# Hybrid decoder layer on 8 cores: x first and memory tiles later, the norm of x applied after the projection, and half of the weight differences on GpSimd

## The chip, the cores and the metric

The kernel runs on 8 cores of one Trainium2 chip, all with the same program on different tokens. The time is device microseconds of the slowest core. A run of the kernel is one launch; no core exchanges data with another.

## What is computed (the reference, cut)

One layer over 2048 prompt tokens and 8 short sample sequences of 4 tokens, with D_MODEL = 1024, everything in f32:

```python
h = rms_norm(x, pre_g)                       # x * rsqrt(mean(x*x) + eps) * g, per token
z = h @ w_in                                 # 1024 -> 24 tiles of 128 columns
cb, cc, ch, cz, q, k, v, sz, mq, mz = split(z)
u = cc * ch
y_conv = cb * short_conv(u, conv_w) * silu(cz)                 # 3 taps over time, 384 channels
y_swa  = swa_attention(q, k, v, window 128, ALiBi, sinks) * silu(sz)   # 6 heads, 2 kv heads
m = rms_norm(mem, mem_g);  mk = m @ w_mk;  mv = m @ w_mv       # 256 memory rows
y_mem  = mem_attention(mq, mk, mv) * silu(mz)                  # 4 heads
y = concat(y_conv, y_swa, y_mem) @ w_out
out = x + rms_norm(y, post_g)
```

Keys, values, memory keys and values and the last two conv inputs are outputs too.

## The kernel before

Each core has 256 prompt tokens of its own, a halo of 128 tokens in front and 4 sample tokens: 388 columns (`NT`), of which most tiles use 260. Features lie on partitions. Every matrix product is made of three f32r products: a value is split into a high part (`_hi`, a rounding copy) and a low part (`_lo`, the difference), and the program sums hi·hi, hi·lo and lo·hi in PSUM.

The weights come as 36 tiles of 128 x 1024 (512 KB), 28 for the input side and 8 for the output. A tile `n` is loaded into `w_raw[n % 6]` by SyncE's queue (`load_w`), ScalarE makes `w_hi` of it (`w_high`, two halves), and VectorE or GpSimd the difference `w_lo` (`w_low`, `split`), two halves each. `POOL_TILES` are GpSimd's. ScalarE works `HI_LEAD` = 4 tiles ahead of TensorE and the differences `LO_LEAD` = 3 ahead.

`IN_TILES` is the order of the input tiles, and the programs of all engines are loops over it, written by hand: each engine executes in order what its loop emits at each name. MK, MV are the memory keys and values, V0, K0, Q0-2 values, keys and queries, Z the gates, M0-1 the queries into memory, and CC, CH, CZ, CB the four tiles of each third of the convolution. TensorE projects tile after tile (`project_k`, 8 steps of 3 matmuls) into a ring of three PSUM banks `pj`; between tiles stand the pieces of attention in the banks `pa`: `SWA_S`, `SWA_T`, `SWA_V` name after which tile the scores, the transposition of the probabilities and the product with the values of each of two token blocks come (`MEM_S/T/V` and `SAMP_S/T/V` for memory and sample). VectorE's part of that is `swa_max` (scores plus bias, row maximum), `swa_norm`, `swa_pt` (masked copy out of PSUM) and `swa_y32`, ScalarE's `swa_exp`.

Before the first x tile the kernel before does the memory tiles: `m_hi`, `m_lo`, MK0, MK1, the row sums of squares (`mem_sums`), their spread over partitions (`mem_spread`), then the same for x (`token_sums`, `spread`), and with the spread factors h = x * gain * r (`h_32_of`, `h_hi_of`, `h_lo_of`) and MV0, MV1. All TensorE time between them is filled with matmuls on ones (`keep_warm`). Only then V0, K0, Q0 and the rest follow.

SyncE's queue issues all transfers in one fixed order. It waits before some: before the first `bias` for h, before the second for the third `sw_max` (the same buffer), before the sample's caches for the 12th score, and before what is needed at the end (`g_post` ... `res`, then eight stores) for `sw_exp` and for tile MV1. Whatever stands behind such a wait, weight tiles too, is issued later.

## Time and profile before

| | us |
|---|---|
| median of 2 runs (range) | 167.19 (166.43 to 167.94) |
| profiled execution, own time | 166.3 |
| its span, slowest core (core 6) | 164.0 |
| spans of the 8 cores | 158.8 to 164.0 |
| busy PE, DVE, ACT, POOL (core 6) | 146.9, 106.1, 83.9, 41.1 |

The profiled execution's time is 2.3 us above its span: that lies around the first and last instruction. All rows below are of core 6 unless another core is named. PE is TensorE, DVE VectorE, ACT ScalarE, POOL GpSimd, SPq SyncE's queue. A PE that is busy is not a PE at its peak; what counts is where it has gaps.

### The profile page before, as it was taken

The page shows a single profiled execution, that of the slowest core. Times are in us where ns is not written, and L with a number is a line of the kernel's source. Part 1 is how long each engine was busy: PE and PEld are TensorE (multiplying, and loading weights), DVE is VectorE, ACT ScalarE, POOL GpSimd, SP SyncE. Part 2 cuts the span into 40 slices and gives each one's busy share as a digit, 9 for nine tenths or more (in the row PEclk, how much of TensorE's full clock was granted, in tenths as well). Part 3 has the DMA queues.
Part 4 walks back from the last instruction along what each step waited for, and adds up shares of the span by engine and source line. Part 5 has one row for each costly group of instructions (what it writes and reads, how often), then busy time and mean ns, then how long its engine had stood idle before and what let it go on. Part 6 is the DMA issues. An engine that isn't in the chain of part 4 may idle for free.

```text
span 164.0 us, 2925 instructions; the slowest of 8 cores (158.8 to 164.0 us)
## 1 busy us (share of the span) xinstructions
PE 146.9 (90%) x1102; PEld 133.3 (81%) x1102; DVE 106.1 (65%) x237; ACT 83.9 (51%) x213; POOL 41.1 (25%) x46
## 2 busy tenths in 40 slices
PE   7591979799999999679986999999999999999990
PEld 7491979798999999568976798898989997788840
DVE  0573007679981669994999699969965756113393
ACT  3474628327658778714591385376545135202440
POOL 2023745300606070600061051050240601400131
PEclk9997599879999999999999999999999999999999
DMA  4999995183019980990189879899260009600034
GB/s 80 243 226 300 343 317 208 36 207 150 4 39 308 292 321 11 285 389 28 36 246 284 155 165 291 148 315 333 73 214 0 0 0 272 114 5 0 0 132 160
DMA packets 11502, 27.58 MB, mean 168 GB/s; under 512 B 2944, under 2 KB 4672, under 8 KB 11488
## 3 DMA queue, kind: packets, MB, share of 16 engines
q1 hardware_dynamic: 11488, 27.39, 58.4%
q8 instruction: 9, 0.15, 0.3%
q14 instruction: 5, 0.04, 0.1%
HBM read 26.00 MB, written 1.51 MB: 168 GB/s over the span
## 4 chain that ended last, share of the span: by engine, by line
PE 62%; DVE 20%; DMA 7%; issue 3%; ACT 3%; POOL 2%; SPq 2%; POOLq 0%; DVEq 0%; ACTq 0%
PE pj L490 37%; PE pa L490 23%; DMA m_g<-in_mt 7%; DVE w_lo L990 4%; DVE s_sb L1113 3%; DVE prob L1125 3%; DVE prob L1124 2%; DVE sq_rest L1026 2%; DVE pt L1133 1%; PE pa L642 1%; SPq L355 1%; DVE nmmx L1157 1%; DVE pa L1007 1%; POOL o_rstd L448 1%; DVE s_den L1191 1%
## 5 line engine op out<-in xcount | busy, mean ns | idle before, releaser
L490 PE MATMUL pj<-h_hi,w_hi 128*128 128x260 f32 (+2 forms) x192 | 56.4, 294 | 0.3 <-DVE w_lo L990 0.3
L490 PE MATMUL pj<-h_lo,w_hi 128*128 128x260 f32 (+2 forms) x192 | 55.3, 288 | 0.0
L490 PE MATMUL pj<-h_hi,w_lo 128*128 128x260 f32 (+2 forms) x192 | 55.2, 287 | 0.0
L443 POOL TENSOR_TENSOR w_lo<-w_raw,w_hi 128x512 fp32r<-128x512 f32 x18 | 24.6, 1386 | 73.8 <-ACT w_hi L788 73.8
L788 ACT ACTIVATE w_hi<-w_raw 128x512 fp32r<-128x512 f32 x65 | 36.9, 625 | 2.4 <-DMA w_raw<-in_weights 2.4
L490 PEld LDWEIGHTS pj<-h_hi,w_hi 128*128 128x128 f32 x192 | 36.1, 188 | 2.4 <-issue 1.3
L490 PEld LDWEIGHTS pj<-h_hi,w_lo 128*128 128x128 f32 x192 | 36.2, 188 | 0.0
L490 PEld LDWEIGHTS pj<-h_lo,w_hi 128*128 128x128 f32 x192 | 36.1, 188 | 0.0
L990 DVE TENSOR_TENSOR w_lo<-w_raw,w_hi 128x512 fp32r<-128x512 f32 x48 | 32.0, 710 | 2.1 <-ACT w_hi L788 2.0
L490 PE MATMUL pa<-ones 128*128 128x128 f32 x88 | 12.8, 302 | 1.1 <-DVE ones L1255 1.1
L490 PEld LDWEIGHTS pa<-ones 128*128 128x128 f32 x88 | 12.2, 218 | 1.1 <-DVE ones L1255 1.1
L490 PE MATMUL pa<-w_hi,y_hi 128*128 128x512 f32 x32 | 12.6, 393 | 0.0
L490 PE MATMUL pa<-w_lo,y_hi 128*128 128x512 f32 x32 | 12.5, 391 | 0.0
L490 PE MATMUL pa<-w_hi,y_lo 128*128 128x512 f32 x32 | 12.5, 390 | 0.0
L490 PE MATMUL pj<-m_hi,w_hi 128*128 128x256 f32 x16 | 6.0, 372 | 5.3 <-DVE m_lo L1016 5.3
L990 DVE TENSOR_TENSOR w_lo<-late_raw,w_hi 128x512 fp32r<-128x512 f32 x4 | 2.6, 689 | 10.1 <-ACT w_hi L788 10.1
L490 PEld LDWEIGHTS pj<-m_hi,w_hi 128*128 128x128 f32 x16 | 4.1, 258 | 5.6 <-issue 5.6
L788 ACT ACTIVATE w_hi<-late_raw 128x512 fp32r<-128x512 f32 x6 | 3.5, 624 | 10.2 <-DMA late_raw<-in_weights 10.2
L852 ACT ACTIVATE prob<-s_sb,nmx 128x257 f32<-128x257 f32 x12 | 6.0, 499 | 3.2 <-DVE nmx L1113 3.2
L490 PEld LDWEIGHTS pa<-w_hi,y_hi 128*128 128x128 f32 x32 | 6.0, 188 | 1.6 <-issue 0.4
L490 PEld LDWEIGHTS pa<-w_hi,y_lo 128*128 128x128 f32 x32 | 6.0, 188 | 1.3
L490 PEld LDWEIGHTS pa<-w_lo,y_hi 128*128 128x128 f32 x32 | 6.0, 188 | 1.2
(186 smaller groups left out, 241.0 us busy)
## 6 DMA issues: line engine op xcount, KB each, us to landing
w_raw<-in_weights SPq DMA_DIRECT2D x31, 512.0 KB, 8.8
x_t<-in_xt SPq DMA_DIRECT2D x4, 388.0 KB, 11.3
...
late_raw<-in_weights SPq DMA_DIRECT2D x3, 512.0 KB, 8.2
...
m_g<-in_mt SPq DMA_DIRECT2D x1, 512.0 KB, 10.9
g_post<-in_post_g SPq DMA_DIRECT2D x1, 512.0 KB, 10.9
```

The costliest lines, as they stand in the source:

```text
L355: sp.dma_start(w_raw[n][:, part], weights[n][:, part]).then_inc(signal, 16)
L443: pool.tensor_tensor(w_lo[slot][:, part], raw[:, part], w_hi[slot][:, part].bitcast(F32), ALU.subtract).then_inc(pool_split, 1)
L448: pool.tensor_tensor(out, of, neg_half[:, 0:n], ALU.pow).then_inc(signal, 1)
L490: return pe.matmul(out, lhsT, rhs, start=start, stop=stop)
L642: last = pe.transpose(pa[3 + hh][:, (2 * kt + tb) * P:(2 * kt + tb + 1) * P], mprob[:, 2 * hh + tb, kt * P:(kt + 1) * P], ident[:])
L788: return act.activation(out, in_, ACT.Copy, scale=scale)
L852: last = act.activation(prob[:, h, 0:2 * W + 1], s_sb[:, h, 0:2 * W + 1], ACT.Exp, bias=nmx[:, h:h + 1], scale=-1.0, accum_out=den[:, h:h ...
L990: return dve.tensor_tensor(out, whole, high.bitcast(F32), ALU.subtract)
L1026: dve.tensor_tensor(sq_rest[:], sq_rest[:] if i else sq[:, KT // 2, :], sq[:, k % SQ, :], ALU.add).then_inc(rest_added, 1)
L1113: last = dve.tensor_tensor_reduce(out=s_sb[:, h, 0:2 * W], in0=pa[a][:, e * 2 * W:(e + 1) * 2 * W], in1=bias[:, h, :], scale=-1.0, scalar= ...
L1124: need(step(dve.tensor_tensor(prob[:, hs, 0:W], prob[:, hs, 0:W], prob[:, hs, W:2 * W], ALU.add)))
L1125: dve.tensor_tensor(prob[:, hs, 0:W], prob[:, hs, 0:W], rden[:, hs].unsqueeze(2).to_broadcast([P, 2, W]), ALU.mult).then_inc(sw_p, 1)
```

## The change

The order of the tiles becomes V0, K0, Q0-2, Z0-2, M0-1, Z3-4, MK0-1, MV0-1, then the convolution as before. x and the first three weight tiles are loaded first; the memory is one transfer behind weight tile 7. The high and low parts are made of x * gain, without the factor of the norm. The sums of x's squares go through TensorE before Q1 and the spread before Q2 (`X_SUMS`, `X_SPREAD`), with a square root on ScalarE and a reciprocal on VectorE in place of GpSimd's power. The factor r_x is multiplied into the finished tile: in place in its PSUM bank for Q, Z, M and CZ (`norm`), on the way out for K0 and CC (CC by r_x squared, in the convolution's product with CH), after the transposition for V0, and on CZ once more by GpSimd for CB (`conv_scale`). The memory's high parts and squares are made by ScalarE at Z0 to M0 (`M_AT`), its sums go through TensorE after Z3 and its spread after Z4 (`M_COLS`, `M_SPREAD`). GpSimd has every second weight tile from 2 on, the differences of k, and of y in all three branches. The multiplication of the memory probabilities by 1/sum goes from VectorE to ScalarE. The window's attention stands one or two tiles later (`SWA_S/T/V`). Of the warming matmuls only those of `WARM` are left.

In the transfers, the second `bias` moves from ahead of weight tile 17 to ahead of tile 11, and the block of end data and stores moves from ahead of tile 24 to ahead of tile 22; MV1, for which it waits, is now tile 15 in place of 3.

```diff
-IN_TILES = ["MK0", "MK1", "MV0", "MV1", "V0", "K0", "Q0", "Q1", "Q2", "Z0", "Z1", "Z2", "M0", "M1", "Z3", "Z4"]
+IN_TILES = ["V0", "K0", "Q0", "Q1", "Q2", "Z0", "Z1", "Z2", "M0", "M1", "Z3", "Z4", "MK0", "MK1", "MV0", "MV1"]
...
+FIRST_ORDER = [(name, k) for k in range(0, 4) for name in ("V0", "K0")] + [("Q0", k) for k in range(0, 4)]
+FIRST_ORDER += [(name, k) for k in range(4, 8) for name in ("V0", "K0")] + [("Q0", k) for k in range(4, 8)]
+
+WARM = {("V0", 0): 13, ("K0", 0): 3, ("V0", 2): 2, ("Q0", 0): 3}
+
+X_SUMS, X_SPREAD = ("Q1", 0), ("Q2", 0)
+X_PIECES = [(0, 1), (1, 2), (2, 4), (4, 6), (6, 8)]
 
...
-POOL_TILES = [n for n in range(6, N_TILES) if n % 3 == 0]
+MSQ = 8
+POOL_TILES = [n for n in range(2, N_TILES) if n % 2 == 0]
...
-SWA_S, SWA_T, SWA_V = ["Z0", "M1"], ["Z2", "Z4"], ["M0", "CC0"]
+SWA_S, SWA_T, SWA_V = ["Z1", "Z3"], ["M0", "MK0"], ["M1", "MK1"]
 MEM_S, MEM_T, MEM_V = ["CC0", "CC1"], ["CZ0", "CZ1"], ["CB0", "CB1"]
-V_TURN, MK_SPLIT = "Q1", "Q1"
+M_AT = {"Z0": (0, 1), "Z1": (2, 3), "Z2": (4, 5), "M0": (6, 7)}
+V_TURN, M_COLS, M_SPREAD, MK_SPLIT = "Q2", "Z3", "Z4", "MV0"
 SAMP_S, SAMP_T, SAMP_V = "CZ0", "CH1", "CB1"
...
             load_half(0, 0)
-            load_m(0)
+            load_x(0)
             load_half(1, 0)
-            load_m(1)
+            load_x(1)
+            load_x(2)
             load_half(0, 1)
+            load_half(2, 0)
             load_half(1, 1)
-            load_m(2)
-            for i in range(len(X_PIECES)):
-                load_x(i)
-            load_w(2)
+            load_x(3)
+            load_x(4)
+            load_half(2, 1)
+            load_w(3)
             sp.dma_start(ident[:], ident_d).then_inc(ident_loaded, 16)
-            for n in range(3, 8):
+            for n in range(4, 7):
                 load_w(n)
+            sp.wait_ge(h_ready, KT)
+            sp.wait_ge(squares, KT)
+            sp.dma_start(bias[:], bias_d[0]).then_inc(bias_loaded, 16)
             for to, of in ((seen, seen_d), (sink, sinks.to_broadcast([P, NH]))):
                 sp.dma_start(to[:], of).then_inc(swa_loaded, 16)
+            load_w(7)
+            sp.dma_start(m_t[:], mt_d).then_inc(mt_loaded, 16)
             for n in range(8, 11):
                 load_w(n)
-            sp.wait_ge(h_ready, KT)
-            sp.dma_start(bias[:], bias_d[0]).then_inc(bias_loaded, 16)
-            for n in range(11, 15):
+            sp.wait_ge(sw_max, 3)
+            sp.dma_start(bias[:], bias_d[1]).then_inc(bias_loaded, 16)
+            for n in range(11, 14):
                 load_w(n)
             for to, of in ((st_in, state_d), (cwt, cw_d)):
                 sp.dma_start(to[:], of).then_inc(conv_loaded, 16)
-            for n in range(15, 17):
-                load_w(n)
-            sp.wait_ge(sw_max, 3)
-            sp.dma_start(bias[:], bias_d[1]).then_inc(bias_loaded, 16)
-            for n in range(17, 21):
+            for n in range(14, 18):
...
             sp.wait_ge(sw_s, NH * NBLK)
             for to, of in ((kt_s, kt_d), (v_c, cache_v), (mkt_s, mkt_d), (mv_c, cache_mv), (bias_s, bias_s_d),
                            (sink_s, sink_s_d)):
                 sp.dma_start(to[:], of).then_inc(cache_loaded, 16)
-            for n in range(21, 24):
+            for n in range(18, 22):
                 load_w(n)
 
...
+            split(2, [0])
+            add_squares(squares, sq, SQ, range(KT // 2), sq_sum, sq_added)
+            split(2, [1])
+            split(4)
+            split(6)
+            for n, name in enumerate(IN_TILES):
+                if n + LO_LEAD in POOL_TILES and n + LO_LEAD >= 8:
+                    split(n + LO_LEAD)
+                if name == "Z0":
+                    pool.wait_ge(k_hid, 1)
+                    pool.tensor_tensor(k_lo[:], k_sb[:], k_hi[:].bitcast(F32), ALU.subtract).then_inc(k_lowed, 1)
+                    pool.tensor_tensor(r2_x[:], r_x[:], r_x[:], ALU.mult).then_inc(squared, 1)
+                if name == "M0":
+                    add_squares(m_squares, msq, MSQ, range(KT), msq_sum, m_adds)
+                if name == after(M_COLS):
+                    pool.wait_ge(m_means, 1)
+                    power(rstd[:, 4:6], mean[:, 4:6], 2, m_rstds)
+                for i in range(NBLK):
+                    if name == after(SWA_V[i]):
+                        swa_y_lo(i)
+                for p in range(2):
+                    if name == after(MEM_V[p]):
+                        mem_y_lo(p)
+                if name[:2] == "CB":
+                    conv_scale(int(name[2]))
+                if n and IN_TILES[n - 1][:2] == "CB":
+                    conv_y_lo(int(IN_TILES[n - 1][2]))
+            conv_y_lo(2)
+            for n in range(N_IN + LO_LEAD, N_TILES):
+                if n in POOL_TILES:
+                    split(n)
...
+                if name[:2] == "MK":
+                    project_mem_keys(name)
+                elif name[:2] == "MV":
+                    project_mem_values(int(name[2]))
+                else:
+                    for k in range(KT):
+                        if (name, k) == X_SUMS:
+                            token_sums()
+                        if (name, k) == X_SPREAD:
+                            spread()
+                        project_k(name, k)
                 if name == V_TURN:
                     turn_values()
+                if name == M_COLS:
+                    mem_sums()
+                if name == M_SPREAD:
+                    mem_spread()
                 for i in range(NBLK):
...
             def h_hi_of(k):
-                act.wait_ge(h_32s, k + 1)
-                copy(h_hi[:, k, :], (pa[0], pa[2])[k % 2][:, 0:NT]).then_inc(h_his, 1)
+                act.wait_ge(xt_loaded[piece(k)], 16)
+                copy(h_hi[:, k, :], x_t[:, k, :], gain[:, 0, k:k + 1]).then_inc(h_his, 1)
 
...
+            def mem_norm(p):
+                for hh in range(2):
+                    act.wait_ge(mm_rden, 2 * p + hh + 1)
+                    for u in (2 * hh, 2 * hh + 1):
+                        last = copy(mprob[:, u, :], mprob[:, u, :], mrden[:, u:u + 1])
+                    last.then_inc(mm_p, 1)
...
+            def norm(name):
+
+                ps = banks[BANK[name]][:, 0:NOUT]
+                dve.wait_ge(proj_done, AT[name] + 1)
+                dve.wait_ge(kept, 1)
+                if name[0] in "QM":
+                    dve.scalar_tensor_tensor(out=ps, in0=ps, scalar=SCALE, in1=r_x[:, HALO:NT], op0=ALU.mult,
+                                             op1=ALU.mult).then_inc(normed, 1)
+                else:
+                    dve.tensor_tensor(ps, ps, r_x[:, HALO:NT], ALU.mult).then_inc(normed, 1)
...
+                elif name[:2] == "CC":
+                    if j == 0:
+                        dve.wait_ge(squared, 1)
```

Three places, where the order of the instructions shows what the diff does not. SyncE's queue around the second `bias`; `w_raw5` behind it is weight tile 11 in the kernel changed, and tile 17 in the kernel before. Before:

```order
L385 DMA st_in<-in_state 128x6
L385 DMA cwt<-in_conv_w 128x9
L346 DMA w_raw3<-in_weights 128x1024
L346 DMA w_raw4<-in_weights 128x1024
L389 DMA bias_49<-in_bias 128x1536
L346 DMA w_raw5<-in_weights 128x1024
L346 DMA w_raw0<-in_weights 128x1024
```

Changed:

```order
L388 DMA m_t_56<-in_mt 128x2048
L354 DMA w_raw2<-in_weights 128x1024
L354 DMA w_raw3<-in_weights 128x1024
L354 DMA w_raw4<-in_weights 128x1024
L392 DMA bias_49<-in_bias 128x1536
L354 DMA w_raw5<-in_weights 128x1024
L354 DMA w_raw0<-in_weights 128x1024
```

The waiting transfer now stands in front of tile 11, of which ScalarE makes the high part in its turn at Z2, right behind the exponentials that follow the same `sw_max`.

VectorE between the normed probabilities of the first token block and their masked copy `pt` (`w_lo`, `gate`, `mq_lo` are a weight's difference, an applied gate and a query's low part). Before:

```order
L1125 TENSOR_TENSOR prob<-prob,rden 128x2x128
L990 TENSOR_TENSOR w_lo6<-w_raw2,w_hi6 128x512 x2
L1060 SCALAR_TENSOR_TENSOR gate<-tanh_t,pj2 128x260
L1133 TENSOR_TENSOR pt<-pa0,seen 128x2x256
L1133 TENSOR_TENSOR pt<-pa1,seen 128x2x256
L1133 TENSOR_TENSOR pt<-pa2,seen 128x2x2x128
```

Changed:

```order
L1206 TENSOR_TENSOR prob<-prob,rden 128x2x128
L1067 TENSOR_TENSOR w_lo3<-w_raw5,w_hi3 128x512 x2
L1138 SCALAR_TENSOR_TENSOR gate<-tanh_t,pj2 128x260
L1112 SCALAR_TENSOR_TENSOR pj0<-pj0,r_x 128x260
L1084 SCALAR_TENSOR_TENSOR m_lo<-m_t_56,x_g,m_hi 128x256 x2
L1214 TENSOR_TENSOR pt<-pa0,seen 128x2x256
L1214 TENSOR_TENSOR pt<-pa1,seen 128x2x256
L1214 TENSOR_TENSOR pt<-pa2,seen 128x2x2x128
```

Tile 11's difference (`w_lo3<-w_raw5`) is now ahead of `pt`, with a norm and two low parts of memory besides.

ScalarE ahead of the copy `mpt` of the first pair of memory heads, at CZ0. Before, where `w_raw3` and `w_raw4` are weight tiles 21 and 22:

```order
L864 ACTIVATE mprob_66,msums<-pa4,nmmx 128x256 x2
L788 ACTIVATE w_hi5<-w_raw3 128x512 x2
L788 ACTIVATE w_hi6<-w_raw4 128x512 x2
L788 ACTIVATE mpt_68<-pa3 128x512
L788 ACTIVATE mpt_68<-pa4 128x512
```

Changed, the same two tiles:

```order
L920 ACTIVATE mprob_68,msums<-pa4,nmmx 128x256 x2
L847 ACTIVATE w_hi5<-w_raw3 128x512 x2
L847 ACTIVATE mprob_68<-mprob_68,mrden 128x256 x4
L847 ACTIVATE w_hi6<-w_raw4 128x512 x2
L847 ACTIVATE mpt_70<-pa3 128x512
L847 ACTIVATE mpt_70<-pa4 128x512
```

The row `w_hi6<-w_raw4` is in both; what moved is its transfer, which SyncE's queue now issues behind the block that waits for MV1, and four copies of `mprob` came in.

## Rows read from the trace of the kernel before

**Rows 1.** Busy time by stage, x tiles to CB0 and CC1 to the last output matmul

```profile
38.44:104.70 66.26, 61.52 (x507) 56.90 (x505) 54.25 (x125) 40.26 (x109) 16.89 (x12) 1.00 0.66 183
104.70:154.12 49.42, 49.22 (x337) 43.61 (x338) 28.12 (x69) 20.85 (x50) 10.20 (x8) 1.00 0.41 115
```

**Rows 2.** Timeline of PE: start, duration; idle before and its releaser in brackets

```profile
7.72 0.36 PE L490 MATMUL pj<-m_hi,w_hi 128*128 128x256 f32 x1 [2.02 <-DVE m_lo L1016]
...
15.68 0.55 PE L490 MATMUL pj<-m_hi,w_hi 128*128 128x256 f32 x1 [3.30 <-DVE m_lo L1016]
...
38.44 0.34 PE L490 MATMUL pj<-h_hi,w_hi 128*128 128x388 f32 x1
```

**Rows 3.** The chain that ended last: start, duration, what

```profile
92.91 6.00 PE pj L490 x48
...
104.70 3.10 PE pj L490 x24
```

**Rows 4.** GB/s in 40 slices (4.1 us each), and ScalarE's first waits for transfers

```profile
GB/s 80 243 226 300 343 317 208 36 207 150 4 39 308 292 321 11 285 389 28 36 246 284 155 165 291 148 315 333 73 214 0 0 0 272 114 5 0 0 132 160
6.55 0.91 ACT L788 ACTIVATE m_hi<-m_g 128x256 fp32r<-128x256 f32 x2 [4.31 <-DMA m_g<-in_mt]
14.51 1.71 ACT L788 ACTIVATE m_hi<-m_g 128x256 fp32r<-128x256 f32 x4 [2.38 <-DMA m_g<-in_mt]
```

**Rows 5.** Stages of 2 us; the third number from the end is TensorE's clock

```profile
16.00:18.00 2.00, 2.00 (x11) 2.00 (x11) 0.73 (x2) 2.00 (x7) 1.26 (x2) 0.50 1.00 324
...
22.00:24.00 2.00, 1.48 (x14) 1.29 (x12) 0.16 (x1) 0.43 (x2) 1.24 (x2) 1.00 1.00 311
```

**Rows 6.** ScalarE: a group by form, then its timeline at the first exponentials

```profile
L788 ACT ACTIVATE m_hi<-m_g 128x256 fp32r<-128x256 f32 x8 | 3.5, 499 | 6.7 <-DMA m_g<-in_mt 6.7
...
61.99 0.51 ACT L852 ACTIVATE prob<-s_sb,nmx 128x257 f32<-128x257 f32 x1 [1.40 <-DVE nmx L1113]
...
64.96 1.14 ACT L788 ACTIVATE w_hi<-w_raw 128x512 fp32r<-128x512 f32 x2
```

**Rows 7.** Issues on SyncE's queue, and ScalarE where it waited for tiles 11 and 24

```profile
46.10 0.33 SPq L381 DMA_DIRECT2D bias<-in_bias  x1
...
78.88 0.33 SPq L396 DMA_DIRECT2D kt_s<-in_kt  x1
...
83.24 0.37 SPq L404 DMA_DIRECT2D g_post<-in_post_g  x1
...
97.92 13.55 SPq L346 DMA_DIRECT2D w_raw<-in_weights  x7
54.35 1.15 ACT L788 ACTIVATE w_hi<-w_raw 128x512 fp32r<-128x512 f32 x2 [0.83 <-DMA w_raw<-in_weights]
...
107.89 1.15 ACT L788 ACTIVATE w_hi<-w_raw 128x512 fp32r<-128x512 f32 x2 [0.82 <-DMA w_raw<-in_weights]
```

**Rows 8.** Core 2, issue of the tile behind the first bias: to landing

```profile
w_raw<-in_weights SPq DMA_DIRECT2D x1, 512.0 KB, 5.2
```

**Rows 9.** From the memory's sums to their spread, timeline

```profile
22.52 0.16 DVE L1226 TENSOR_SCALAR mean<-pa 128x2 f32<-128x2 f32 x1 [5.79 <-PE pa L490]
22.76 0.71 POOL L448 TENSOR_TENSOR rstd<-mean,neg_half 128x2 f32<-128x2 f32 x1 [2.80 <-DVE mean L1226]
23.57 0.69 ACT L788 ACTIVATE m_diag<-ident,rstd 128x128 f32<-128x128 f32 x2 [4.47 <-POOL rstd L448]
```

**Rows 10.** VectorE and GpSimd at the first block's probabilities, timeline

```profile
63.49 1.29 DVE L990 TENSOR_TENSOR w_lo<-w_raw,w_hi 128x512 fp32r<-128x512 f32 x2
65.55 0.43 DVE L1125 TENSOR_TENSOR prob<-prob,rden 128x256 f32<-128x256 f32 x1
66.97 2.81 POOL L443 TENSOR_TENSOR w_lo<-w_raw,w_hi 128x512 fp32r<-128x512 f32 x2 [5.85 <-ACT w_hi L788]
67.27 1.37 DVE L1125 TENSOR_TENSOR prob<-prob,rden 128x256 f32<-128x256 f32 x1
71.19 1.87 DVE L1133 TENSOR_TENSOR pt<-pa,seen 128x512 f32<-128x512 f32 x3
```

More of the change, by code:

```diff
@@ L125, in columns @@
 def columns(name):
-    if name[0] in "KV":
+    if name in ("K0", "V0"):
         return 0, NT
@@ L416, in _ @@
             sp.dma_start(mv_p, mv_sb[0:NM // NCORES, 0, :]).then_inc(stored, 16)
-            for n in range(24, N_TILES):
+            for n in range(22, N_TILES):
                 load_w(n)
@@ L437, in _, with split @@
             step, need = chain(pool, pool_step)
-            def split(n):
+            def split(n, of=(0, 1)):
                 slot, raw = n % WS, raw_of(n)[0]
-                for half, part in enumerate(halves(n)):
+                for half in of:
+                    part = halves(n)[half]
                     pool.wait_ge(w_his, ACT_HALVES.index((n, half)) + 1)
@@ L946, in _ @@
                         mem_pt(p)
+                if name == "K0":
+                    act.wait_ge(evacuated, EVAC["K0"])
+                    copy(k_hi[:], k_sb[:]).then_inc(k_hid, 1)
                 if name in TAKEN:
                     take(name)
+                if name == V_TURN:
+                    act.wait_ge(v_turned, 1)
+                    copy(vn_s[:], pa[2][0:ST, 3 * P:4 * P], rstd[0:ST, 3:4])
+                    for c in range(3):
+                        last = copy(v_sb[:, c, :, :].rearrange("p v d -> p (v d)"), pa[2][:, c * P:(c + 1) * P], rstd[:, c:c + 1])
+                    last.then_inc(v_ready, 1)
+                for k in M_AT.get(name, ()):
+                    m_hi_of(k)
+                    m_square(k)
+                if name == after(M_COLS):
+                    act.wait_ge(m_rstds, 1)
+                    for c in range(2):
+                        last = copy(m_diag[:, c * P:(c + 1) * P], ident[:], rstd[:, 4 + c:5 + c])
+                    last.then_inc(m_diags, 1)
+                if name == after(M_SPREAD):
+                    act.wait_ge(m_spread, 1)
+                    copy(r_m[:], pa[4][:, NM:2 * NM]).then_inc(m_kept, 1)
+                if name == "MV1":
+                    act.wait_ge(proj_done, AT["MV1"] + 1)
+                    for b in range(2):
+                        copy(mv_sb[:, b, :], pa[3 + b][:, 0:NM], rstd[:, 4 + b:5 + b]).then_inc(mv_ready, 1)
                 if name == MK_SPLIT:
@@ L951, in _ @@
                     copy(mk_hi[:], mk_sb[:]).then_inc(mk_his, 1)
-                if name == V_TURN:
-                    act.wait_ge(v_turned, 1)
-                    copy(vn_s[:], pa[3][0:ST, 3 * P:4 * P])
-                    copy(v_sb[:].rearrange("p b v d -> p (b v d)"), pa[3][:, 0:3 * P]).then_inc(v_ready, 1)
+                for p in range(2):
+                    if name == after(MEM_S[p]):
+                        mem_norm(p)
                 for i in range(NBLK):
@@ L1292, in _ @@
                 before = IN_TILES[n - 1]
-                if before[0] == "Z" or before[:2] == "CZ":
+                if before in NORMED:
                     evac(before)
-                if name in EVAC and name[0] != "Z" and name[:2] != "CZ":
+                if name in NORMED:
+                    norm(name)
+                elif name in EVAC:
                     evac(name)
+                for k in M_AT.get(before, ()):
+                    m_lo_of(k)
+                if name == after(M_COLS):
+                    m_stats()
                 if name == MK_SPLIT:
@@ L1317, in _ @@
                 for p in range(2):
-                    if name == after(MEM_V[p]):
-                        mem_y_lo(p)
                     if name == MEM_S[p]:
```

374 lines of the change are left out of this document (163 added, 211 removed).

## The prediction, made before the kernel changed was run

> **What bounds the kernel now.** I read the stages first [rows 1]. From the first x tile (38.4 us) to tile CC1 (104.7) TensorE is busy 61.5 of 66.3 us, from there to the last output product 49.2 of 49.4. So from 38.4 on TensorE itself is the bound, with gaps of 4.7 us in all, nearly all between 60 and 92 us where it waits for probabilities. The rest of the span lies ahead: the first memory product starts at 7.7 us, the second half of them at 15.7, the first x product at 38.4 [rows 2]. In those 38.4 us TensorE did four memory tiles, 96 products of 256 columns, at full clock 0.12 us each (a tile of 24 takes 3.0: [rows 3], 6.00 for two), so 11.5 us of work in 38.4. That is what the change goes after. What can spoil it are waits inside the loop, where before there were hardly any.
>
> **The change part by part.** I follow the slowest core's rows, on its clock.
>
> *Start.* The tiles V0, K0, Q0 need x and three weight tiles: 3.2 MB. Before, 2.1 MB were needed for the last memory pieces, and ScalarE got them at 14.5 [rows 4]; by the GB/s row 2.1 MB had moved by 11.6, so landing lags the bytes by 2.9 us. The last x piece is at 2.9 MB, moved by 14.5, so landed at about 17.4; a high and a low part behind it of 0.5 us each, one piece after the other, give 19. TensorE starts as before near 7.5, gets V0 and K0 to step 3 by about 12 and then waits for tile 2's low half on GpSimd. Behind the gap of 3.3 us at 12.4 the clock was 0.5 (of 2.4 GHz, so 1.2 GHz), and 1.0 again at 22 [rows 2, 5]. I take the same here: the three tiles end at 25.1 at half clock for 5 us (20 to 22 without that). With x's sums (0.5) Q1 begins at 25.6. The three tiles are 48 products of 388 columns (0.18 us each by their spacing) and 24 of 260, again 11.5 us, the same work as the four memory tiles. So the rest of the loop starts with the same work left, 12.8 us earlier: **-12.8**.
>
> *Moved products.* Sums, spread and the two of memory now stand on TensorE's path, where before they lay in the filled time: 0.5 + 0.3 + 0.25 + 0.25 = **+1.3**. The waits of before in the loop I take out whole, **-4.7** [rows 1], and put the new ones in their place:
>
> 1. Scores of the first block, after Z1. k's low part is now made by GpSimd behind tile 8's two halves. ScalarE, which works without a pause from 20 us on (a weight tile 1.14, a memory piece 0.5 and its square 0.4 [rows 6]), has tile 8's high part at about 36; GpSimd needs 2.8 for it [rows 10] and 1 for k. That is 39.8, TensorE is there at 38.1: +1.7.
> 2. Transposition after M0: probabilities in after Z2 and M0 are done: the six exponentials take 3.0 (61.99 to 64.96 [rows 6]) behind memory pieces on ScalarE: +1.0.
> 3. Values of the first block, after M1. The third `sw_max` comes at 44. Only then SyncE issues the second bias, and tile 11 behind it. Before, the first bias went out at 46.10 and tile 11 was there at 54.35, 8.3 us later, the queue being empty as it will be here [rows 7]; another core had it 5.2 after its issue [rows 8]. I take 7.5: 51.6. Then its high part 1.14, its low part 1.2 [rows 10], an applied gate, a norm and two memory parts (1.5), and `pt` 1.87 [rows 10]: 57.4, all ahead of the values in VectorE's order. TensorE has M1 done at 51.9: **+5.5**.
> 4. Memory's spread after Z4. VectorE takes the mean only behind the norm of Z4 itself, so the whole chain stands in the open: norm 0.4, mean 0.16, GpSimd's power 0.7, `m_diag` 0.7 [rows 9], the hand-overs 0.3, and ScalarE first has exponentials and a weight tile to finish: +2.9. Nothing of TensorE's is between Z4 and the spread.
> 5. Values of the first memory heads, after CB0. The end's data and the stores go out when MV1 is done, and tiles 22 on behind them; ScalarE wants tile 22 ahead of `mpt`. Before, from the first cache issue (78.88) to tile 24 in (107.89) there were 29.0 us [rows 7]; of that load 2.2 MB (caches, tiles 21 to 23) is not in the way now, 7.7 us at the 290 GB/s of that time: 21.3. The other bound is 2.4 MB at 320 GB/s (7.5) and the 5.2 of [rows 8]: 12.7. I take the middle, 17. `w_hi` and `mpt` are 2.2, and TensorE comes there 14.4 after MV1 (CC0 2.9, scores 0.9, CH0 and CZ0 5.8, transposition and sample 1.8, CB0 3.0): **+4.8**.
>
> Together 15.9. *The clock:* gaps of 5 us are longer than the one that halved it [rows 2, 5]. One such tile costs 2.5; another may be hidden in the wait behind it. +1.5 (0 to 5).
>
> *What I cost at nothing.* VectorE loses 14 half tiles of differences, eight products of h, and the differences of y, and gets 13 norms of 0.4 us in PSUM and four more evacuations; in the loop it has slack, and only its order (3 and 4 above) counts. GpSimd gets 14 more halves of 1.4 us: their cover is the three tiles of lead. Where it isn't enough, see the third rival. From CC1 on there are no gaps to win [rows 1], and none that I see comes: ScalarE's four copies of `mprob` (1.7) lie beside CH and CZ.
>
> *Sum:* -12.8 + 1.3 - 4.7 + 15.9 + 1.5 = +1.2. The profiled execution took 166.3 (span 164.0 and 2.3 around it), so **167.5**, where the median is 167.19. The gain at the start is spent on waits for transfers.
>
> **The rivals.**
>
> *Transfers in time.* Tile 11 in after 5.2 as on core 2 [rows 8] (-2.3), tile 22 at the lower bound (-4.3), no halved clock (-1.5) and the first three tiles without half clock (-1.5): **157.9**. For it: most cores had faster landings than the slowest, and the stores are fewer small pieces. Against: the time is that of the slowest core of eight, all of which load the same things at once.
>
> *GpSimd and VectorE in each other's way (slower).* At 66.97 GpSimd starts two halves, and VectorE's `prob` at 67.27 takes 1.37 where its like takes 0.43 [rows 10]: it ends about when GpSimd's first half does. So a VectorE operation with two SBUF inputs waits for the running GpSimd one, 0.94 us each time. The gate and `pt`, which read PSUM, were not stretched. Before, GpSimd had 8.8 us of work between 56 and 93 us and four such hits on the chain; now it has ten halves, seven additions of squares and two differences of y, 22 us in about 45, and from 24 such operations (two blocks of six for `prob`, the memory parts, the weight tiles) half may be hit, eight more than before: 7.5, of which 2 lie in the waits for transfers: **173.0**. It decides from four hits more on (3.4 us make 2%). The Trainium skill ("SBUF — State Buffer", "SBUF: two separate sides") says the same as a rule: VectorE and GpSimd share a port pair as an exclusive lock, for a VectorE operation with two SBUF inputs too, and the loser blocks for the whole instruction. By that rule every overlap is a hit, which is the 173.0; the trace agrees in the four places where they met.
>
> *The start isn't earlier by as much.* The 512 KB piece of memory needed 10.9 us from issue; if x's last two pieces come 4 us later than I take them, all shifts: **171.5**.
>
> **How the numbers follow.** The forecast, same, gets 0.40 with its own range of 163 to 171: what is certain of the order, priced in the middle. Transfers in time 0.32. The lock 0.22: the mechanism is in the rows, only how many hits fall on the chain is open. A late start 0.06. A measurement of this kernel tells 2% (3.3 us) from no change, so faster is below 163.8 and slower above 170.5. Faster: 0.30 of the second case and 0.02 of the first, 0.32. Slower: 0.19 and 0.05 of the last two and 0.04 of the first, 0.28. Same 0.40. The range takes in both outer cases with the rest of their bounds: 157 to 174.5.
>
> **What would show it.** Q1's first product near 25.6 us; a gap on TensorE of 5 to 6 us ahead of the values at M1, released by `pt`, with ScalarE waiting for tile 11's transfer; 2 to 3 us ahead of `m_diag`'s product behind Z4; ScalarE waiting for tile 22's transfer some 9 us behind MV1 and TensorE ahead of the values at CB0; the clock at 0.5 behind a long gap; `prob` rows of 1.4 us. It is wrong if tiles 11 and 22 are in when ScalarE comes to them (then the second case), or if TensorE's waits at the transpositions name VectorE and not a transfer (then the third).

## The result, and the profile after

The kernel changed is slower: its time is 1.0525 times that of the kernel before (95% interval 1.0459 to 1.059; medians 176.74 and 166.45 us in the same series). The forecast was 167.5, with a range up to 174.5. The ratio goes by undisturbed runs alone, while the medians take in all runs, and the profiled execution, at 176.8 us, is about 1% above the undisturbed ones, so I read its parts and leave its sum to the ratio. Its spans are 172 to 175 us on cores 0, 2, 5 and 7 and 165 to 167 on the others. The slowest is core 7, and all rows are of it unless a core is named.

The stages, Q1 to CB0 with the memory's values and CC1 to the last output matmul, columns as in [rows 1] (after the two times: length, busy time of PE, PEld, DVE, ACT, POOL, the clock, DMA share, GB/s):

```profile
24.62:114.41 89.79, 70.42 (x537) 64.05 (x537) 55.52 (x129) 49.15 (x133) 37.63 (x32) 0.90 0.59 168
114.41:165.04 50.63, 50.63 (x337) 45.09 (x338) 24.12 (x62) 21.73 (x52) 22.80 (x19) 0.97 0.34 103
```

Q1 begins at 24.62, close to the forecast. But before, the loop had 4.7 us of gaps [rows 1]; now the first stage alone has 19.4. CC1, which began at 104.70 before, begins at 114.41, and all that follows takes nearly as long as it did (50.6 and 49.4 us; its first 3.2 us are at half clock). So nearly all of the loss lies between 24.6 and 114.4.

TensorE's timeline at the places of the forecast (idle time before and its releaser in brackets):

```profile
24.62 0.39 PE L542 MATMUL pa<-h_hi,w_hi 128*128 128x260 f32 x1 [0.63 <-DVE w_lo L1067]
...
40.94 0.38 PE L542 MATMUL pa<-k_hi,q_hi 64*128 64x256 f32 x2 [3.20 <-POOL k_lo L507]
...
51.56 0.41 PE L664 MATMUL pa<-ident,prob 128*128 128x128 f32 x2 [1.81 <-DVE prob L1206]
...
63.23 2.40 PE L542 MATMUL pa<-pt,v_sb 128*64 128x192 f32 x16 [5.34 <-DVE pt L1214]
...
76.85 1.22 PE L542 MATMUL pa<-m_diag,ones 128*128 128x256 f32 x2 [3.05 <-ACT m_diag L847]
...
112.43 1.98 PE L542 MATMUL pa<-mpt,mv_sb 128*64 128x256 f32 x8 [5.19 <-ACT mpt L847]
```

The start went another way than forecast, though it ended near it. The clock was 1.00 for all of it, on core 7 and on the seven others from 8 us on, and VectorE took 4.92 us for four low parts of x, beside a busy GpSimd:

```profile
0.00:24.62 24.62, 20.82 (x124) 19.00 (x124) 14.61 (x21) 15.35 (x31) 9.57 (x17) 1.00 0.85 247
15.56 4.92 DVE L1078 SCALAR_TENSOR_TENSOR h_lo<-x_g,h_hi 128x388 fp32r<-128x388 f32 x4 [0.55 <-ACT h_hi L847]
```

All five waits are there, each with the releaser that was named. Behind the two longest stand transfers. SyncE issues the second bias and the end block, and ScalarE waits for tiles 11 and 22:

```profile
49.12 0.33 SPq L392 DMA_DIRECT2D bias<-in_bias  x1
...
57.29 1.16 ACT L847 ACTIVATE w_hi<-w_raw 128x512 fp32r<-128x512 f32 x2 [6.69 <-DMA w_raw<-in_weights]
...
92.74 0.33 SPq L411 DMA_DIRECT2D g_post<-in_post_g  x1
...
110.26 1.15 ACT L847 ACTIVATE w_hi<-w_raw 128x512 fp32r<-128x512 f32 x2 [8.45 <-DMA w_raw<-in_weights]
```

The chain of waits tells the same: bias to tile 11, then values; the stores of 0.5 to 1 us each, one after the other, then 9.27 us for tile 22:

```profile
49.50 7.77 DMA w_raw<-in_weights
57.29 0.64 ACT w_hi L847
...
99.95 0.98 SPq L424
100.97 9.27 DMA w_raw<-in_weights
```

The clock, in short stretches behind the gaps (third number from the end):

```profile
40.94:42.00 1.06, 1.06 (x18) 1.06 (x18) 1.06 (x2) 1.06 (x4) 1.06 (x1) 1.00 0.00 0
43.00:46.00 3.00, 3.00 (x16) 3.00 (x16) 3.00 (x4) 2.15 (x6) 3.00 (x3) 0.50 0.01 3
...
54.00:56.00 2.00, 2.00 (x11) 2.00 (x11) 0.00 (x0) 0.00 (x0) 0.00 (x0) 0.50 0.95 198
...
64.00:66.00 2.00, 2.00 (x16) 0.91 (x13) 2.00 (x3) 0.88 (x4) 2.00 (x3) 0.50 0.96 387
...
77.00:80.00 3.00, 3.00 (x12) 2.82 (x13) 1.44 (x3) 2.26 (x5) 2.61 (x2) 0.50 0.99 381
112.43:117.00 4.57, 4.57 (x20) 3.43 (x21) 2.86 (x8) 3.21 (x11) 3.10 (x4) 0.50 0.99 305
```

After every one of the five gaps on core 7, the 1.81 us one too (with two more of 0.36 and 0.42 right behind it), TensorE works at 0.50 (1.2 GHz). From such rows, one for each microsecond from 20 to 160, I add up 20.5 us at half clock, in which matmuls ran for twice 9.1 us. Those 9.1 us are the price if all of that work goes by the clock. The same sum gives 2.3 us for core 6 before, all of it ahead of 36 us; the gaps in its loop were 0.5 to 1.4 us and its clock stayed at 1.00.

The length of a gap does not settle it, though. In the kernel before, all eight cores have the same two waits for the second block's `prob`, 0.5 and 1.4 us; on cores 1, 2 and 3 half clock follows, on the other five it does not. In the changed kernel the 3.0 us gap at `m_diag` is followed by half clock on cores 0, 2, 3, 5, 6 and 7 and not on 1 and 4, and in both_late (below) core 7 waits 2.57 us for `k_lo` and stays at 1.00. Core 1 before, then core 7 of both_late:

```profile
82.50 0.69 PE L605 MATMUL pa<-ident,prob 128*128 128x128 f32 x2 [1.43 <-DVE prob L1125]
84.00:85.00 1.00, 1.00 (x7) 1.00 (x6) 1.00 (x2) 0.00 (x0) 0.00 (x0) 0.50 1.09 274
...
40.16 0.38 PE L544 MATMUL pa<-k_hi,q_hi 64*128 64x256 f32 x2 [2.57 <-POOL k_lo L509]
40.16:46.00 5.84, 5.84 (x56) 5.70 (x57) 5.80 (x8) 4.19 (x11) 4.87 (x5) 1.00 0.12 46
```

Over the cores of the changed kernel the sum that is 9.1 us on core 7 lies between 5.7 and 10.4. What else decides between the two levels was not tried.

Last, VectorE's and GpSimd's weight differences (count | busy us, mean ns of one), and VectorE ahead of the first block's maxima beside GpSimd:

```profile
L452 POOL TENSOR_TENSOR w_lo<-w_raw,w_hi 128x512 fp32r<-128x512 f32 x32 | 45.1, 1430 | 47.9 <-ACT w_hi L847 47.9
...
L1067 DVE TENSOR_TENSOR w_lo<-w_raw,w_hi 128x512 fp32r<-128x512 f32 x34 | 29.8, 913 | 11.2 <-ACT w_hi L847 11.1
```

```profile
40.16 2.47 DVE L1067 TENSOR_TENSOR w_lo<-w_raw,w_hi 128x512 fp32r<-128x512 f32 x2 [0.89 <-ACT w_hi L847]
...
43.23 2.69 DVE L1084 SCALAR_TENSOR_TENSOR m_lo<-m_t,x_g,m_hi 128x256 fp32r<-128x256 f32 x2
...
40.81 1.28 POOL L508 TENSOR_TENSOR r_x<-r_x 128x388 f32<-128x388 f32 x1
42.94 2.71 POOL L452 TENSOR_TENSOR w_lo<-w_raw,w_hi 128x512 fp32r<-128x512 f32 x2 [0.85 <-ACT w_hi L847]
```

Two halves that took 1.29 us [rows 10] take 2.47, and two memory parts take 2.69, while GpSimd is busy. So the third rival's meetings happen, here some 2.9 us of them ahead of the maxima (with 0.5 us for an undisturbed memory part).

### The profile page after: what moved, and what is told of

Its sections match the earlier page's. It is cut to its first block, busy times and chain, and to the rows that moved or that the text cites. A ratio compares the mean times of both kernels' runs of the same rounds, so it can differ in the third digit from the quotient of the medians.

```text
span 175.0 us, 2865 instructions; the slowest of 8 cores (164.9 to 175.0 us)
## 1 busy us (share of the span) xinstructions
PE 147.7 (84%) x1058; PEld 131.8 (75%) x1058; DVE 100.5 (57%) x221; ACT 89.3 (51%) x224; POOL 72.4 (41%) x71
## 4 chain that ended last, share of the span: by engine, by line
PE 44%; DMA 22%; DVE 11%; ACT 9%; SPq 6%; issue 5%; POOL 2%; POOLq 0%; ACTq 0%; DVEq 0%
DMA w_raw<-in_weights 22%; PE pa L542 22%; PE pj L542 21%; ACT w_hi L847 3%; DVE h_lo L1078 3%; DVE m_lo L1084 2%; DVE s_sb L1194 2%; ACT prob L908 2%; DVE w_lo L1067 2%; SPq L411 1%; DVE pt L1214 1%; SPq L359 1%; ACT sq L860 1%; SPq L364 1%; POOL w_lo L452 1%
## 5 line engine op out<-in xcount | busy, mean ns | idle before, releaser
L452 POOL TENSOR_TENSOR w_lo<-w_raw,w_hi 128x512 fp32r<-128x512 f32 x32 | 45.1, 1430 | 47.9 <-ACT w_hi L847 47.9
L542 PE MATMUL pj<-h_lo,w_hi 128*128 128x260 f32 (+2 forms) x176 | 52.8, 300 | 0.0
L542 PE MATMUL pj<-h_hi,w_lo 128*128 128x260 f32 (+2 forms) x176 | 52.7, 299 | 0.0
L847 ACT ACTIVATE w_hi<-w_raw 128x512 fp32r<-128x512 f32 x65 | 37.2, 623 | 20.8 <-DMA w_raw<-in_weights 20.7
L466 POOL TENSOR_TENSOR msq_sum<-msq_sum,msq 128x256 f32<-128x256 f32 x6 | 4.4, 730 | 13.3 <-ACT msq L867 12.7
L1078 DVE SCALAR_TENSOR_TENSOR h_lo<-x_g,h_hi 128x388 fp32r<-128x388 f32 x8 | 7.3, 954 | 2.2 <-ACT h_hi L847 2.2
L542 PE MATMUL pa<-ones 128*128 128x128 f32 x44 | 7.6, 337 | 1.1 <-DVE ones L1327 1.1
L542 PE MATMUL pa<-pt,v_sb 128*64 128x192 f32 (+1 forms) x32 | 3.8, 444 | 5.3 <-DVE pt L1214 5.3
L542 PEld LDWEIGHTS pa<-ones 128*128 128x128 f32 x44 | 7.3, 251 | 1.1 <-DVE ones L1327 1.1
L902 ACT ACTIVATE tanh_t<-pj 128x260 f32<-128x260 f32 x8 | 3.0, 381 | 8.8 <-DVE pj L1115 8.8
L542 PE MATMUL pa<-mpt,mv_sb 128*64 128x256 f32 x16 | 3.1, 520 | 5.2 <-ACT mpt L847 5.2
```

What stands on the lines that cost most here:

```text
L452: pool.tensor_tensor(w_lo[slot][:, part], raw[:, part], w_hi[slot][:, part].bitcast(F32), ALU.subtract).then_inc(pool_split, 1)
L466: pool.tensor_tensor(total[:], total[:] if i else squares_of[:, ks[0], :], squares_of[:, k % ring, :], ALU.add).then_inc(added, 1)
L542: return pe.matmul(out, lhsT, rhs, start=start, stop=stop)
L847: return act.activation(out, in_, ACT.Copy, scale=scale)
L902: act.activation(tanh_t[:, z % 2, :], ps[:, 0:NOUT], ACT.Tanh, scale=0.5).then_inc(taken, 1)
L1078: dve.scalar_tensor_tensor(out=h_lo[:, k, :], in0=x_t[:, k, :], scalar=gain[:, 0, k:k + 1], in1=h_hi[:, k, :].bitcast(F32), op0=ALU.mult, ...
```

## The experiments

Twelve kernels, each compared with the kernel before on the same chip. The ratio is what counts, since the medians come from several chips; one point of it is 1.66 us.

| kernel | median us | ratio to before | interval |
|---|---|---|---|
| changed kernel | 176.7 | 1.0525 | 1.0459 to 1.059 |
| bias_late | 169.0 | 1.0197 | 1.0087 to 1.0307 |
| end_late | 169.9 | 1.0256 | 1.0191 to 1.032 |
| pool_third | 171.3 | 1.0415 | 1.0286 to 1.0545 |
| warm | 171.7 | 1.037 | 1.0298 to 1.0443 |
| both_late | 163.0 | 0.9875 | 0.9818 to 0.9933 |
| order_all | 163.3 | 0.9929 | 0.9884 to 0.9973 |
| order_all_pool_third | 161.4 | 0.9761 | 0.967 to 0.9851 |
| order_all_warm | 163.4 | 0.9899 | 0.9846 to 0.9952 |
| sums_at_m1 | 162.6 | 0.9807 | 0.9719 to 0.9896 |
| both_late_pool_few | 162.2 | 0.9802 | 0.9692 to 0.9912 |
| both_late_warm | 162.8 | 0.9808 | 0.9685 to 0.993 |
| sums_at_m1_warm | 163.3 | 0.9881 | 0.9776 to 0.9986 |

**The second bias behind tile 13** (bias_late).

```diff
-            sp.wait_ge(sw_max, 3)
-            sp.dma_start(bias[:], bias_d[1]).then_inc(bias_loaded, 16)
             for n in range(11, 14):
                 load_w(n)
+            sp.wait_ge(sw_max, 3)
+            sp.dma_start(bias[:], bias_d[1]).then_inc(bias_loaded, 16)
```

> The second bias, which waits for the third sw_max, is issued behind weight tiles 11 to 13 in place of ahead of them; nothing else changes. Transfers (my theory): in the changed kernel TensorE waits 5.3 us at the values of the first block on core 7 because tile 11 lands 7.8 us after sw_max. Without that the wait falls to 1 us or less, and half-clock time behind it goes too: 5 to 7 us less than the changed kernel's 176.7, 170 to 172. Lock between GpSimd and VectorE: the stretched operations stay where they are, the wait for pt shrinks by 1 or 2 us only, 175 to 176. Clock: with the longest gap of the 40 to 70 us stretch gone, the granted clock there is 1.00 in place of 0.83 and 0.5.

3.3 points less, 5.5 us. TensorE's waits on core 7, the slowest (total, times, longest):

```profile
PE pa L542 <- ACT mpt L847: 5.2, 1, 5.2
PE pa L542 <- ACT m_diag L847: 3.0, 1, 3.0
PE pa L664 <- DVE prob L1206: 2.8, 3, 1.8
```

The wait for `pt` is gone from the list and nothing took its place; the other large ones stand nearly as they were. The clock did not go back to 1.00 there: it is 0.84 from 50 to 70 us, since the gaps on both sides stay. That part of the expectation failed.

**The end block behind tile 24** (end_late).

```diff
+            for n in range(22, 25):
+                load_w(n)
             sp.wait_ge(sw_exp, 3 * NBLK)
...
-            for n in range(22, N_TILES):
+            for n in range(25, N_TILES):
```

> The block of end data and stores, which waits for MV1, is issued behind weight tiles 22 to 24 in place of ahead of tile 22; nothing else changes. Transfers: ScalarE's wait for tile 22 (8.5 us on core 7, 5.4 on core 1) and TensorE's for mpt (5.2 and 2.1) go; tile 25 behind the block is wanted three tiles later and is in. 5 to 6 us less than the changed kernel with the clock at 110 to 120 us: 171 to 172. Lock: no change, since GpSimd's work is the same: 176 to 177.

2.7 points less, 4.5 us. The wait for `mpt` is gone on all cores that I read, the clock from 90 to 130 us is 1.00 on all eight, and core 7 still has its wait for `pt`:

```profile
PE pa L544 <- DVE pt L1216: 6.0, 1, 6.0
```

**Both** (both_late).

> Both moves of SyncE's queue together: second bias behind tiles 11 to 13, end block behind tiles 22 to 24. If the two waits are separate costs, as I hold, the gains add: 176.7 less 7.7 less 6.8 is 162.2, so 161 to 164. If removing the one only uncovers the other wait for the same tiles (a queue that is behind its whole length), the two together give little more than one: 167 to 169. Lock: VectorE's w_lo stays at 0.91 to 0.95 us and its waits stay, the gain stops at 165.

6.5 points less, 10.8 us, where the single gains make 10.0: two separate costs, and with them away the kernel is 1.2% faster than the one before (0.7 to 1.8%). The eight spans, 165 to 175 us before this, lie between 158.3 and 160.8; the spread between cores hung on these transfers too. What TensorE still waits for, on core 0:

```profile
PE pa L544 <- ACT m_diag L849: 3.0, 1, 3.0
PE pa L666 <- DVE prob L1208: 2.9, 3, 1.8
PE pa L544 <- POOL k_lo L509: 2.2, 1, 2.2
```

and its clock is still low behind these:

```profile
40.00:60.00 20.00, 17.12 (x116) 15.35 (x117) 19.50 (x45) 14.65 (x44) 10.82 (x12) 0.74 0.48 152
60.00:80.00 20.00, 16.97 (x140) 15.91 (x138) 14.61 (x39) 9.27 (x26) 8.62 (x7) 0.91 0.61 168
```

Counted as above, 3.0 to 6.4 us by core are lost at half clock.

**The gaps filled** (warm; the transfers as in the changed kernel).

```diff
+                            keep_warm(12, pa[3])     # ahead of swa_turn(0)
+                            keep_warm(20, pa[3])     # ahead of swa_values(0)
+                    keep_warm(14, pa[3])             # ahead of mem_spread()
+                            keep_warm(20, pa[2])     # ahead of mem_values(0)
```

> Matmuls of ones by ones of 128 columns fill TensorE's gaps: 12 ahead of the first transposition of probabilities, 20 ahead of the first block's values, 14 ahead of the memory's spread, 20 ahead of the first memory heads' values (0.19 us each at full clock, so 2.3, 3.8, 2.7 and 3.8 us in gaps of 1.8, 5.3, 3.0 and 5.2 on core 7). Clock: windows of 10 us at 0.66 to 0.85 between 40 and 80 and at 110 us go to 1.00, and the tiles run there at half clock take half the time: 4 to 6 us less, 171 to 173. Transfers and lock: what was late is as late as before, a matmul earlier or later only moves the wait: within 1 us of 176.7; slower by 1 where a gap is shorter than its filling.

1.55 points less, 2.6 us. The clock behaves as expected, core 7:

```profile
40.00:60.00 20.00, 17.86 (x144) 17.40 (x142) 14.52 (x38) 10.40 (x33) 6.52 (x7) 0.95 0.56 163
60.00:80.00 20.00, 19.03 (x157) 18.13 (x158) 17.65 (x43) 11.91 (x34) 12.52 (x10) 0.91 0.56 199
80.00:100.00 20.00, 20.00 (x177) 18.83 (x177) 12.25 (x23) 9.60 (x24) 6.93 (x5) 1.00 0.51 126
100.00:120.00 20.00, 20.00 (x170) 18.39 (x167) 10.77 (x35) 11.86 (x32) 8.71 (x8) 1.00 0.79 227
```

The time lost at half clock falls from 9.1 to 3.4 us on core 7 (what is left follows the unfilled gap at `k_lo`) and to nothing on five cores. That less came back than that has two reasons in the rows. 20 filling matmuls took 4.6 us (0.23 each, not my 0.19), where the gap on core 1 was 2.5. And what TensorE does sooner ahead of a wait for a transfer it waits out there: on core 7 the filling ahead of the values and the wait still left behind it make 4.6 + 2.8 = 7.4 us, in place of a gap of 5.3. The expectation of the other theories, within 1 us of no change, failed.

**GpSimd with fewer tiles** (pool_third).

```diff
-POOL_TILES = [n for n in range(2, N_TILES) if n % 2 == 0]
+POOL_TILES = [2, 4, 6] + [n for n in range(9, N_TILES) if n % 3 == 0]
```

> GpSimd has weight tiles 2, 4, 6 and every third from 9 on, as many as in the kernel before, in place of every second; VectorE has the others. Lock: GpSimd overlaps VectorE's operations with two SBUF inputs less often; w_lo on VectorE goes from 913 ns back to 710, the waits for prob and pt shrink, 4 to 6 us less than the changed kernel, 171 to 173. Transfers: tile 11 and tile 22 come as late as before, at the values and at mpt nothing changes; tile 8 is VectorE's now, so k_lo comes up to 2.8 us earlier (3.2 us of waiting on core 7) and that alone is won, and part of it is lost again at the third sw_max: 174 to 177.

1.1 points less, with intervals that overlap: not told from no change. VectorE's `w_lo` takes 869 to 882 ns by core in place of 913, and not the 710 expected, so 10 of the 32 halves taken from GpSimd hardly changed how often the two meet. It is no strong test of that rival.

**Three more waits by order** (order_all).

```diff
@ GpSimd's loop
-                if n + LO_LEAD in POOL_TILES and n + LO_LEAD >= 8:
-                    split(n + LO_LEAD)
                 if name == "Z0":
...
+                if n + LO_LEAD in POOL_TILES and n + LO_LEAD >= 8:
+                    split(n + LO_LEAD)
@ VectorE's loop (and in the same way m_diag ahead of take(name) on ScalarE)
+                if name == after(M_COLS):
+                    m_stats()
                 before = IN_TILES[n - 1]
...
-                for k in M_AT.get(before, ()):
-                    m_lo_of(k)
-                if name == after(M_COLS):
-                    m_stats()
...
+                for k in M_AT.get(before, ()):
+                    m_lo_of(k)
                 for p in range(2):
```

The last two lines stand behind the window's steps; on ScalarE `m_hi_of` and `m_square` stand behind `swa_exp` in the same way.

> The two moves of the queue, and three of the order on the engines: memory's mean, power and m_diag ahead of the norm and tanh of Z4; k's low part on GpSimd ahead of weight tile 8; memory's high parts, squares and low parts behind the exponentials, maxima and pt of the same place. Order (my theory): m_diag's 3.0 us falls to about 1, k_lo's 2 to 3 us to nothing, prob's 3.3 us to 2 since four memory pieces (1.8 us) no longer stand ahead of the exponentials: 4 to 5 us less than both_late, so 158 to 160. Clock: the fewer gaps also save half-clock time, 1 to 2 us more, down to 156. Lock: the reordered pieces meet GpSimd at other places, at most 1 to 2 us less than both_late.

A miss: the gain expected was 4 to 5 us and there is none (0.9929 beside 0.9875). On core 0 the first transposition stands 23.0 us behind Q1's start, 2.9 earlier than in both_late (25.9). Nearly all of it is given back at the wait for `m_diag`: the product that waits there stands 45.6 us behind Q1's start, and 45.8 in both_late.

```profile
PE pa L544 <- ACT m_diag L849: 5.2, 1, 5.2
PE pa L666 <- DVE prob L1208: 3.1, 3, 1.7
```

VectorE and GpSimd show why, core 0:

```profile
56.47 2.67 DVE L1086 SCALAR_TENSOR_TENSOR m_lo<-m_t,x_g,m_hi 128x256 fp32r<-128x256 f32 x2
59.05 3.47 DVE L1069 TENSOR_TENSOR w_lo<-w_raw,w_hi 128x512 fp32r<-128x512 f32 x2
...
54.97 2.72 POOL L454 TENSOR_TENSOR w_lo<-w_raw,w_hi 128x512 fp32r<-128x512 f32 x2
57.64 1.21 POOL L472 TENSOR_TENSOR y_lo<-o_sum,y_hi 128x384 fp32r<-128x384 f32 x1
58.81 3.16 POOL L454 TENSOR_TENSOR w_lo<-w_raw,w_hi 128x512 fp32r<-128x512 f32 x2
```

The memory parts moved behind `pt` now meet GpSimd's work, and four operations take 6.1 us in place of some 2.3 (best rows 0.48 and 0.65). The norm of Z3, the second block's maxima, the exponentials and, behind these on ScalarE, `m_diag` all come later.

**The same with fewer tiles on GpSimd** (order_all_pool_third; the POOL_TILES of pool_third).

> As order_all, with GpSimd's tiles 2, 4, 6 and every third from 9 on. With the transfers in time, what the share of GpSimd costs or gives stands alone. Lock: 10 halves fewer of 1.4 us on GpSimd, VectorE's w_lo and m_lo less stretched; 2 to 3 us less than order_all. Load: VectorE has 10 halves of 0.65 us more, 6.5 us, in a loop where it is busy some 65 per cent; where its order counts (ahead of pt and of prob) it gets later: 0 to 2 us more than order_all. Nothing of both: within 1 us.

1.7 points less than order_all, 2.8 us, as the lock has it; `m_diag` is down to 2.8 to 3.8 us. The intervals just part. This is the lowest ratio of all, 2.4% faster than the kernel before, but its interval overlaps those of both_late, sums_at_m1 and both_late_pool_few.

**The same with 8 and 4 filling matmuls** (order_all_warm).

> As order_all, with 8 matmuls of ones ahead of the first transposition of probabilities and 4 ahead of the memory's spread (0.19 us each, 1.5 and 0.8 us, inside the gaps that are left). Clock: if the gaps that are left still bring the clock down to 0.5 for some us, filling them saves 1 to 2 us against order_all; if they are short enough that the clock stays up, within 0.5 us.

No difference that could be told.

**The memory's sums earlier** (sums_at_m1; the rest as in order_all_pool_third). TensorE's `mem_sums` also moves behind the values of the same tile.

```diff
-V_TURN, M_COLS, M_SPREAD, MK_SPLIT = "Q2", "Z3", "Z4", "MV0"
+V_TURN, M_COLS, M_SPREAD, MK_SPLIT = "Q2", "M1", "Z3", "MV0"
```

> As order_all_pool_third, with the memory's sums of squares through TensorE behind the first block's values at M1 in place of behind Z3, and their spread behind Z3 in place of Z4, so that the mean, the power and m_diag come ahead of the second block's six exponentials. Order: TensorE's wait for m_diag (2.8 to 3.8 us) falls to under 1 us, 161.4 to 158.5. Clock: the gap of 50 to 70 us with a mean clock of 0.84 goes too, 1 us more, 157.5. If another engine is behind anyway there (the second block's maxima on VectorE), TensorE only waits at the scores or the turn behind: 160.5 to 161.5.

The third outcome: nothing gained. On core 0 `m_diag` costs 2.1 in place of 3.2 us, and the second block's probabilities are now late (0.49, 1.43 and 0.42 us):

```profile
PE pa L666 <- DVE prob L1208: 5.8, 6, 2.6
PE pa L544 <- ACT m_diag L849: 2.1, 1, 2.1
```

The six waits for `prob` are of both blocks; in order_all_pool_third there were three, 3.5 us, all of the first.

**Hardly any tiles on GpSimd** (both_late_pool_few; 2, 4 and 6 alone).

> As both_late (163.0), with weight tiles 2, 4 and 6 alone on GpSimd and all others on VectorE; GpSimd keeps the sums, k's and y's low parts. Lock: where GpSimd does not run, a weight half takes VectorE 0.65 us as in the kernel before, so its mean falls from 0.93 to 0.70, and single rows over 1 us are there only where a sum or a y is on GpSimd. Load: VectorE gets 28 halves of 0.65 us more (18 us) less 34 times 0.25 that the lock took (8.5): some 10 us more in all; if only the lock counted, 161 to 162; if VectorE has no slack in the order, 164 to 167.

That the two engines hold each other up is shown in the rows: with GpSimd nearly quiet, VectorE's halves and memory parts are short (core 5 here, core 0 of both_late below it):

```profile
L1069 DVE TENSOR_TENSOR w_lo<-w_raw,w_hi 128x512 fp32r<-128x512 f32 x60 | 42.4, 746 | 7.1 <-ACT w_hi L849 7.1
...
L1086 DVE SCALAR_TENSOR_TENSOR m_lo<-m_t,x_g,m_hi 128x256 fp32r<-128x256 f32 x8 | 4.0, 536 | 0.0
```

```profile
L1069 DVE TENSOR_TENSOR w_lo<-w_raw,w_hi 128x512 fp32r<-128x512 f32 x34 | 30.0, 919 | 6.5 <-ACT w_hi L849 6.4
L1086 DVE SCALAR_TENSOR_TENSOR m_lo<-m_t,x_g,m_hi 128x256 fp32r<-128x256 f32 x8 | 6.9, 900 | 0.0
```

Yet the time is that of both_late within the intervals: 26 halves taken from GpSimd cost VectorE 12 us more, and it had them. The wait for `k_lo` is gone on all eight cores, and on core 0 the first transposition stands 23.2 us behind Q1's start in place of 25.9. Its own wait stays, at 2.9 to 4.4 us by core where both_late has 2.9 to 4.7: on core 7 the first maximum was ready at 42.3, and ScalarE began the exponentials only at 43.21, behind memory pieces.

**Filling in both_late, and in sums_at_m1** (both_late_warm: 12 ahead of the transposition, 12 ahead of the spread; sums_at_m1_warm: 10 ahead of the transposition).

> As both_late, with 12 matmuls of ones ahead of the first transposition of probabilities and 12 ahead of the memory's spread (2.3 us each). Clock: both_late has a mean clock of 0.83 from 50 to 70 and 0.91 to 0.95 from 70 to 90 us, which is some 7 us of matmuls at half clock in 40; with the gaps filled it stays at 1.00 and 2 to 3.5 us are saved: 159.5 to 161. Order: what is waited for comes no earlier, so what the clock saves ahead of a wait is lost in it: 162 to 163.5.

> As sums_at_m1, with 10 matmuls of ones ahead of the first transposition (1.9 us in a gap of 2.6). Clock: what half clock is left behind that gap goes, 1 us less than sums_at_m1; otherwise within 0.5 us of it.

Neither is told from its like without filling: 0.9808 beside 0.9875, and 0.9881 beside 0.9807.

## Why the prediction was wrong

By its own steps, on core 7 (the forecast's span 165.2, measured 175.0, so 9.8 too low):

- *Start*, Q1 at 25.6: 24.6, 1.0 better. That it came so near is luck. I had the three tiles end at 25.1 with 5 us at half clock, and at 20 to 22 without; the clock was 1.00 throughout, and they ended at 23.2. The place of the half clock was taken by VectorE, with 4.92 us for four low parts of x for which I had 0.5 us each, and GpSimd's sums of squares and weight difference ran beside them. I have also counted x's sums (0.5) twice, in the 25.6 and in the +1.3.
- *Wait 1*, scores, +1.7: 3.2. Right place and releaser; ScalarE had waited 1.1 and 1.9 us for the weight tiles ahead.
- *Wait 2*, transposition, +1.0: 2.6 in three pieces (1.81, 0.36, 0.42). Mis-sized by 1.6; by the rows VectorE's operations ahead of the maxima were stretched beside GpSimd, which the sum had left to a rival. That stretch delays the probabilities, but it does not make the wait alone: in both_late_pool_few it is gone and TensorE, sooner there itself, still waits 2.9 to 4.4 us. What sets this wait stays open.
- *Wait 3*, values, +5.5: 5.3. The `sw_max` was at 49.1 and not 44, but TensorE was late by about as much (M1 done at 57.9 and not 51.9). Tile 11's high part began 8.2 us behind the bias's issue; I had 7.5.
- *Wait 4*, spread, +2.9: 3.05.
- *Wait 5*, mpt, +4.8: 5.2. The end block went out at 92.7, and tile 22's high part began 17.5 behind it; I had 17.
- *The clock*, +1.5 with 5 as its upper end: 9.1 by the rows. **This is the step that failed**, 7.6 of the 9.8 us. I let only the gaps of 5 us halve the clock, one tile's worth behind one of them. On this core all five gaps did it, down to 1.8 us, for 3.4 us each and 6.8 behind the last. The row that should have warned me was in the prediction: the gap that had halved it before was 3.3 us long [rows 2, 5], and two of my own waits (2.9 and 4.8) were of that size or near it. TensorE's busy time bears the 9.1 out: from Q1 to the last output product it is 121.05 us, so 111.9 without them, and before it was 110.7 for the same work, to which the three moved products add 0.8.

The waits add to 19.4, all of TensorE's idle time in the loop, in place of 15.9. So 3.5 for the waits and 7.6 for the clock, less 1.0 for the start and 0.5 for the sums counted twice, make 9.6 of the 9.8.

What the runs say of the theory: the two waits for transfers are causes and not only names, since moving the two blocks of the queue alone, with no other change, takes away 10.8 us, where my terms gave 10.3. Each of the two gains also holds the half clock behind its wait, so they don't price the bare waits. The half clock itself is shown by warm: the clock rows go to 1.00 and the kernel gets 2.6 us faster without any wait having been removed. So 2.6 us of the clock's price is shown by a run, and the rest of the 9.1 is read from rows. How much of it could be won in all stays open, since filling costs time of its own and the next wait takes back a part.

The rival of GpSimd and VectorE was right as a mechanism: both_late_pool_few shows 746 beside 919 ns and 536 beside 900. It was wrong in part as to the place, since `prob` is not stretched now (0.43 us, on all eight cores), while the low parts of x, weights and memory are. No run shows it as the main thing that made the kernel slower: fewer tiles on GpSimd gained 2.8 us in one order of the work (order_all beside order_all_pool_third), and nothing that could be told in two others (pool_third, both_late_pool_few). These runs also load VectorE more, so they don't price the stretching by itself. The Trainium skill ("SBUF — State Buffer", "SBUF: two separate sides") has VectorE and GpSimd exclude each other for such operations. The trace agrees for the stretched rows, with 2.47 and 2.69 us in place of 1.3 and 1.0; but the hits that made 173.0 were put in part on `prob`, which meets no GpSimd operation in the changed kernel. Transfers in time, the rival at 157.9, is what both_late does; its ratio of 0.9875 makes 164.2 of the 166.3 from which the forecast was counted. The 3.0 to 6.4 us at half clock that are left there may be most of the difference; the rival had put them at nothing, and took off another 1.5 for a half clock at the start that never came.
